# A decoder layer on eight cores: history held by tile, its room reused early, and the up product taken with standing tokens

## What was changed

On the long cores: (1) the history is held as `xh[tile][rounded, rest][k]` instead of two tensors over all its tokens, it is loaded and processed in parts of 4 and 3 tiles instead of 3.5 and 3.5; (2) two raw weight homes and three rounded-weight homes lie under the first tiles of the history, and are used as soon as the last history group (`vb`) is done with a tile, for two loads and three splits; (3) the gate `ga` is split like the other gates; (4) the up product is split with standing tokens, 512 features at a time, its result (tokens on the partitions) is turned by four transposes, and the turned features are split for the down product; the order of up, down and turns is new. The short cores take the new layout of the history, in one part as before.

The diff, cut to its core:

```diff
-PLAIN = (("ga",),)
+EARLY_SPLITS = (3, 5, 6)
+PAIRS = FF // 512
+MLP_SLOTS = (2, 3, 0, 1)
...
-EARLY = Shape(2, 3, 1)
-LATE = Shape(0, 7, 2)
+EARLY = Shape(2, 3, (3,))
+LATE = Shape(0, 7, (4, 3))
...
-             (("out", 1), 1): [("turn_x", 0), ("turn_x", 1)]}
+             (("out", 0), 1): [("turn_x", 0)], (("up", 0), 0): [("turn_x", 1)], (("up", 1), 1): [("turn_u", 0)]}
+    attention = len(parts)
+    parts += [(("up", p), i, 2) for i in range(2) for p in range(2)]
+    for p in range(2, PAIRS):
+        ups, downs = [(("up", p), i, 2) for i in range(2)], [(("down", j), 0, 1) for j in (2 * p - 2, 2 * p - 1)]
+        after[("down", 2 * p - 2), 0] = [("turn_u", p)]
+        if p == 2:
+            parts += ups[0:1] + [(("down", j), 0, 1) for j in (0, 1)] + ups[1:]
+            after[("down", 0), 0] = [("turn_u", 1)]
+        else:
+            parts += ups
+        parts += downs
+    parts += [(("down", j), 0, 1) for j in (2 * PAIRS - 2, 2 * PAIRS - 1)]
     first = len(units) + 2
-    splits = [("split_w", first + n) for n, (key, i, count) in enumerate(parts) if key not in PLAIN]
-
-    def split():
-        items.extend(splits[0:1])
-        del splits[0:1]
+    splits = [("split_w", first + n) for n in range(len(EARLY_SPLITS), len(parts))]
+
+    def split(last):
+        while splits and splits[0][1] <= first + last:
+            items.append(splits.pop(0))
 
     for p in range(2):
-        split()
+        split(len(EARLY_SPLITS) + p)
         units.append(("qb", p))
         items.append(("unit", len(units) - 1))
     for n, (key, i, count) in enumerate(parts):
-        if key not in PLAIN or n < 2:
-            split()
-        units.append((key[0] + "_w",) + key[1:] + (i,))
-        items.append(("plain" if key in PLAIN else "wide", key, i, count, first + n))
+        split(n + WIDE_SLOTS if n + WIDE_SLOTS < attention else n + WIDE_SLOTS - 1)
+        units.append((key[0] + "_w",) + key[1:] + ((i,) if key[0] != "down" else ()))
+        if key[0] == "down" and key[1] < 2 * PAIRS - 2:
+            items.append(("down_w", key[1], first + n, (0, 1)))
+        elif key[0] != "down":
+            items.append(("wide", key, i, count, first + n))
         items.extend(after.get((key, i), []))
         if n and parts[n - 1][0][0] == "br" and parts[n - 1][0][1] != c and parts[n - 1][0] != ("br", b, 1):
             items.append(("merge",) + parts[n - 1][0][1:])
         if key == ("br", b, 1):
             items.append(("merge", b, 1))
-    base = len(units)
-    order = [("up", 0), ("up", 1), ("down_w", 0), ("down_w", 1)]
-    order += [(name, j) for j in range(2, FF // 256) for name in ("up", "down_w")]
-    units.extend(order)
-    at = {x: base + n for n, x in enumerate(order)}
-    items.extend([("up_a", 0), ("up_a", 1), ("up_b", 0), ("split_w", at["down_w", 0]), ("u_split", 0),
-                  ("up_b", 1), ("split_w", at["down_w", 1]), ("u_split", 1)])
-    for j in range(2, FF // 256):
-        items.extend([("unit", at["up", j]), ("split_w", at["down_w", j]), ("u_split", j)])
-        if j < FF // 256 - 2:
-            items.append(("down_w", j - 2, at["down_w", j - 2], (0, 1)))
     for half in range(2):
-        items.extend([("down_w", j, at["down_w", j], (half,)) for j in range(FF // 256 - 4, FF // 256)])
+        items.extend([("down_w", j, len(units) - 2 * PAIRS + j, (half,)) for j in (2 * PAIRS - 2, 2 * PAIRS - 1)])
         items.append(("x2", half))
...
+                if t in EARLY_SPLITS:
+                    items.append(("split_w", len(units) + 2 + EARLY_SPLITS.index(t)))
...
-            xh_hi = sb(st, "xh_hi", [P, KT, HIST], F32R)
-            xh_lo = sb(st, "xh_lo", [P, KT, HIST], F32R)
+            xh = sb(st, "xh", [P, NH, 2, KT, P], F32R)
...
-                w_more = sb(st, "w_more", [P, EXTRA, UNIT])
-                wh = sb(st, "wh", [P, WIDE_SLOTS, UNIT], F32R)
+                    w_after_rest = sb(rest, "w_after_rest", [P, EXTRA - 2, UNIT], F32R)
+                w_after = sb(st, "w_after", [P, EXTRA - 2, UNIT])
+                wh_after = sb(st, "wh_after", [P, UNIT], F32R)
+                with ExitStack() as rest:
+                    w_tile_rest = sb(rest, "w_tile_rest", [P, 2, UNIT], F32R)
+                w_tile = sb(st, "w_tile", [P, 2, UNIT])
+                wh_tile = sb(st, "wh_tile", [P, 3, UNIT], F32R)
+                w_more, w_more_rest = [[x[:, 0, :], x[:, 1, :]] + [y[:, n, :] for n in range(EXTRA - 2)]
+                                       for x, y in ((w_tile, w_after), (w_tile_rest, w_after_rest))]
                 with ExitStack() as mlp:
                     hm = sb(mlp, "hm", [P, KT, T])
-                    u_hi, u_lo = [sb(mlp, n, [P, 4, 2, T], F32R) for n in ("u_hi", "u_lo")]
-                    ur, u_t = [sb(mlp, n, [P, 2, 2, T]) for n in ("ur", "u_t")]
+                    u_hi, u_lo = [sb(mlp, n, [P, 2, H, P], F32R) for n in ("u_hi", "u_lo")]
+                    ur, u_t = [sb(mlp, n, [P, H, P]) for n in ("ur", "u_t")]
...
+                if not ns and u - TAIL - SLOTS in (0, 1):
+                    sp.wait_ge(sem("job_done"), DONE["tile", "vb", u - TAIL - SLOTS] + 1)
+                if u == TAIL + SLOTS + (0 if ns else 2):
                     wait_hist_over(sp)
                 load_unit(u)
...
+                elif key[0] == "up":
+                    hi, lo = m_hi, m_lo
+                    pe.wait_ge(sem("hm_lo"), i + 1)
                 w_h, w_l = wide_halves(u, 4)
                 for k in range(4):
                     mm = product(bank(JOB[job]), hi[:, 4 * i + k, :], lo[:, 4 * i + k, :], w_h[:, k, :], w_l[:, k, :],
                                  i == 0 and k == 0, i == count - 1 and k == 3)
                 mm.then_inc(sem("wide_done"), 1)
...
             def down_w(it):
                 _, j, u, halves = it
-                n = WIDE[u]
+                n, p = WIDE[u], j // 2
                 pe.wait_ge(sem("wide_lo"), n + 1)
-                pe.wait_ge(sem("u_lo"), j + 1)
+                pe.wait_ge(sem("side_free"), SIDE["turn_u", p] + 1)
                 w_h, w_l = wide_halves(u, 2)
                 for half in halves:
                     for k in range(2):
                         c = slice(half * 512, (half + 1) * 512)
-                        mm = product(ps[:, 4 + half, :], u_hi[:, j % 4, k, :], u_lo[:, j % 4, k, :], w_h[:, k, c],
+                        f = j % 2 * 2 + k
+                        mm = product(ps[:, 4 + half, :], u_hi[:, p % 2, f, :], u_lo[:, p % 2, f, :], w_h[:, k, c],
                                      w_l[:, k, c], j == 0 and k == 0, j == FF // 256 - 1 and k == 1)
                 if len(halves) == 2:
...
+                elif kind == "turn_u":
+                    wait_evac(pe, ("wide", ("up", it[1])))
+                    side_done(it, turn_heads(u_t))
...
+                elif key[0] == "up":
+                    if key[1]:
+                        wait_evac(act, ("wide", ("up", key[1] - 1)))
+                    act.activation(ur[:, :, :], src.rearrange("p (h n) -> p h n", h=H), ACT.Relu).then_inc(sem("relu"), 1)
...
-                    if n == 0:
+                    if n < 3:
+                        wait_job(act, ("tile", "vb", n + 2))
+                    elif n == 3:
                         wait_hist_over(act)
                     act.wait_ge(sem(f"w_in{PLACE[u]}"), 16 * LOADS[u])
...
                 elif kind == "turn_x":
+                    act.wait_ge(sem("hm_made"), it[1] + 1)
+                    k = slice(4 * it[1], 4 * it[1] + 4)
+                    copy(m_hi[:, k, :], hm[:, k, :]).then_inc(sem("hm_hi"), 1)
                     act.wait_ge(sem("x1_made"), it[1] + 1)
                     square_sum(x1[:, it[1] * 512:(it[1] + 1) * 512], it[1])
                     if it[1]:
                         act.wait_ge(sem("eps_set"), 1)
                         root(eps[:, 1:2], "table_again")
-                elif kind == "u_split":
-                    j = it[1]
-                    wait_evac(act, ("unit", UNIT_AT["up", j]))
-                    if j >= 4:
-                        act.wait_ge(sem("wide_done"), WIDE[UNIT_AT["down_w", j - 4]] + 1)
-                    copy(u_hi[:, j % 4, :, :], u_t[:, j % 2, :, :]).then_inc(sem("u_hi"), 1)
+                elif kind == "turn_u":
+                    p = it[1]
+                    wait_side(act, it)
+                    if p >= 2:
+                        act.wait_ge(sem("wide_done"), WIDE[UNIT_AT["down_w", 2 * p - 3]] + 1)
+                    copy(u_hi[:, p % 2, :, :], heads(6)).then_inc(sem("u_hi"), 1)
...
+                if key[0] == "up":
+                    dve.wait_ge(sem("relu"), key[1] + 1)
+                    if key[1]:
+                        wait_side(dve, ("turn_u", key[1] - 1))
+                    evac(job, tt(u_t[:, :, :], src.rearrange("p (h n) -> p h n", h=H), ur[:, :, :], ALU.mult))
+                    return
...
                     k, c = slice(4 * it[1], 4 * it[1] + 4), PAR["norm_mlp"] + 4 * it[1]
```

(119 more changed lines are left out.)

21 lines of the change are left out of this document (7 added, 14 removed).

## The computation

```python
def trunk_layer(x, lw, norm_mix, norm_mlp, w_up, w_down, st):
    y, st_new = hybrid_mixer(rms_norm(x, norm_mix), lw, st)
    x = x + y
    hm = rms_norm(x, norm_mlp)
    x = x + jnp.square(jax.nn.relu(hm @ w_up)) @ w_down
    return x, st_new

# in hybrid_mixer: two recurrences over all earlier tokens (HGRN2, mLSTM), two convolutions,
    proj = h @ w_in
    (qa, fa, ia, ga, qb, kb, vb, ob, igb, fgb, bc, cc, xc, ad, gd, gates) = jnp.split(proj, _split_points(), axis=-1)
...
    branches = jnp.stack([o_a, o_b, o_c, o_d], axis=2)
    proj_br = jnp.einsum('btnc,ncd->btnd', branches, w_branch)
    gate = jax.nn.sigmoid(gates.reshape(bt, t, N_BRANCH, D_MODEL))
    merged = jnp.sum(gate * proj_br, axis=2)
    out = merged @ w_out
```

## Baseline

| | us |
|---|---|
| time, median of 3 | 507.64 (507.34 to 508.91) |
| the profiled execution | 506.64 |
| its span on the slowest core, core 5 | 504.9 |
| spans of the long cores 1, 3, 5, 7 | 502.7, 503.0, 504.9, 503.6 |
| spans of the short cores 0, 2, 4, 6 | 486.9, 487.8, 486.0, 487.2 |
| core 5: TensorE busy | 480.0 (95%) |
| core 5: VectorE busy, ScalarE busy | 302.5 (60%), 214.0 (42%) |
| core 5: TensorE's share of the chain that ended last | 66% |
| core 5, 376 to 403 us: TensorE busy, granted clock | 25.91 of 27.00, 0.89 |

### Its profile

The page is one execution under the profiler, slowest core; times in us unless marked ns, Lnnn a source line. Parts: engine busy times, 40 slices in busy tenths (PEclk is TensorE's granted clock), DMA queues, the critical chain, the costliest instruction groups (busy, mean ns, idle before and its releaser), DMA issues.

```text
span 504.9 us, 6809 instructions; the slowest of 8 cores (486.0 to 504.9 us)
## 1 busy us (share of the span) xinstructions
PE 480.0 (95%) x2772; PEld 418.9 (83%) x2772; DVE 302.5 (60%) x504; ACT 214.0 (42%) x274; POOL 1.3 (0%) x10
## 2 busy tenths in 40 slices
PE   4999999989999999999999999899969999999994
PEld 3999999977888988888888868677858899999983
DVE  1446975879986481632441388979993274444462
ACT  2246866781111302403011386669741453333331
POOL 0000000000000000000000000000000000000000
PEclk9999999989999999999999999999988999999998
DMA  8999800053000400080000799989996769899951
GB/s 205 345 369 339 298 1 0 1 178 156 0 1 0 156 12 1 0 321 14 0 1 1 260 399 416 363 293 351 384 388 241 268 217 312 327 348 294 356 120 47
DMA packets 18196, 98.26 MB, mean 195 GB/s; under 512 B 1860, under 2 KB 5836, under 8 KB 7280
## 3 DMA queue, kind: packets, MB, share of 16 engines
q1 hardware_dynamic: 18160, 97.77, 54.3%
HBM read 96.12 MB, written 1.64 MB: 194 GB/s over the span
## 4 chain that ended last, share of the span: by engine, by line
PE 66%; DVE 18%; ACT 7%; issue 4%; DMA 3%; SPq 0%; DVEq 0%; ACTq 0%
PE ps L712 19%; PE ps L718 12%; PE ps L719 12%; PE ps L720 12%; DVE w_rest L1521 3%; DVE w_more_rest_late L1521 3%; DVE w_lo_late L1521 2%; DMA w_raw<-in_wts 2%; DMA w_more_late<-in_wts 2%; ACT wh_late L1154 2%; PE ps L842 1%; DVE dec_late L1521 1%; PE ps L1000 1%; PE ps L987 1%; PE ps L975 1%
## 5 line engine op out<-in xcount | busy, mean ns | idle before, releaser
L718 PE MATMUL ps<-w_hi_late,xh_hi_late 128*128 128x512 f32 x168 | 68.2, 406 | 1.5 <-DVE w_lo_late L1521 1.5
L720 PE MATMUL ps<-w_hi_late,xh_lo_late 128*128 128x512 f32 x168 | 66.3, 394 | 0.0
L719 PE MATMUL ps<-w_lo_late,xh_hi_late 128*128 128x512 f32 x168 | 66.0, 393 | 0.0
L712 PE MATMUL ps<-xo,w_raw 128*128 128x128 f32 (+2 forms) x512 | 59.9, 278 | 0.0
L712 PEld LDWEIGHTS ps<-xo,w_raw 128*128 128x128 f32 x512 | 59.3, 191 | 0.4 <-issue 0.2
L1521 DVE TENSOR_TENSOR w_more_rest_late<-w_more_late,wh_late 128x2048 fp32r<-128x2048 f32 x21 | 48.0, 2290 | 19.3 <-ACT wh_late L1154 19.3
L1521 DVE TENSOR_TENSOR w_rest<-w_raw,wh_late 128x2048 fp32r<-128x2048 f32 x19 | 43.2, 2289 | 10.1 <-ACT wh_late L1154 10.1
L1154 ACT ACTIVATE wh_late<-w_more_late 128x2048 fp32r<-128x2048 f32 x21 | 39.9, 1912 | 10.6 <-DMA w_more_late<-in_wts 9.0
L718 PEld LDWEIGHTS ps<-w_hi_late,xh_hi_late 128*128 128x128 f32 x168 | 32.0, 191 | 8.3 <-issue 2.3
L720 PEld LDWEIGHTS ps<-w_hi_late,xh_lo_late 128*128 128x128 f32 x168 | 31.8, 189 | 7.0
L719 PEld LDWEIGHTS ps<-w_lo_late,xh_hi_late 128*128 128x128 f32 x168 | 32.1, 191 | 6.1
(11 more groups left out here) (345 smaller groups left out, 874.4 us busy)
## 6 DMA issues: line engine op xcount, KB each, us to landing
w_raw<-in_wts SPq DMA_DIRECT2D x50, 1024.0 KB, 8.3
w_more_late<-in_wts SPq DMA_DIRECT2D x35, 1024.0 KB, 8.6
xh_raw_late<-in_x_hist SPq DMA_DIRECT2D x4, 896.0 KB, 12.1
w_raw<-in_wts SPq DMA_DIRECT2D x4, 256.0 KB, 8.5
xo<-in_x_own SPq DMA_DIRECT2D x2, 350.0 KB, 6.1
x_late<-in_x_tok SPq DMA_DIRECT2D x1, 512.0 KB, 8.5
g_fin_late<-in_g_fin SPq DMA_DIRECT2D x1, 512.0 KB, 9.4
out_y_t<-hm_late SPq DMA_DIRECT2D x2, 256.0 KB
```

Of the source, the lines that this page charges most:

```text
L712: mm = pe.matmul(bank(JOB[it])[:, x * n:(x + 1) * n], w[:, k, x * P:(x + 1) * P], src[:, k, 0:n], start=k == 0, stop=k == nk - 1)
L718: pe.matmul(out, lh, rh, start=first, stop=False)
L719: pe.matmul(out, lh, rl, start=False, stop=False)
L720: return pe.matmul(out, ll, rh, start=False, stop=last)
```

## On the chip

Change in run time: +0.28%.

| | before | after |
|---|---|---|
| time, median (20 executions before, 19 after), us | 506.87 | 508.63 |
| ratio, 95% interval | | 1.0028 (1.0014 to 1.0041) |
| profiled execution, us | 506.64 | 507.97 |
| spans of the long cores 1, 3, 5, 7 | 502.7, 503.0, 504.9, 503.6 | 503.3, 503.2, 506.1, 505.3 |
| spans of the short cores | 486.0 to 487.8 | 482.2 to 486.2 |

A twentieth execution of the changed kernel took 573.75 us, with a granted clock of 0.81 to 0.84 on cores 0 to 3, and is left out of the median and the ratio.

A forecast was written before the change was run, and what follows sets the result against it. The long cores, with TensorE busy nearly throughout, were taken to set the end. The terms 9.3 + 1.3 + 3.5 - 2 - 1 = 11 us off gave 496.5 us, range 491 to 502.

The forecast's parts named there:

- The long cores bound the time, with 17 us of room down to the short ones: Whole kernel: the odd (long) cores set the end, and the even (short) cores bound any gain at about 17 us.
- The plain up product becomes cheaper by 9.3 us on the path: Up product: sixteen units at 3.57 us become sixteen at 2.77 plus eight turns of 0.44, 57.1 to 47.8 us.
- 2 us of stalls from VectorE and transfers: Up and down products: VectorE has little room and weights must come at 365 GB/s, so 2 us are lost.
- The gate `ga` saves 1.3 us: One gate's two plain units, 3.44 us each, become 2.77 each when split: 1.3 us off.
- 3.5 us from the early lead in the gate stage and from turns hidden behind matmuls: Gate stage: one split won, idle time filled by a deeper lead, turns before the up product hidden: 3.5 us gained.
- The early splits delay the history's small steps by 1 us: Last history group: splits placed there may delay the group's own small steps, costing 1 us.
- The 4 + 3 halves of the history are neutral: History: processing the tiles in halves of 4 and 3 neither gains nor costs time.
- The rival that was named: All 32 units paced by transfers and VectorE in series, 3.4 us each: 16 us more, about 512; slower given 0.04.

## Afterwards

### Why the prediction was wrong

The prediction was 496.5 us (491 to 502), and the kernel took 508.6 us, against 506.9 before: a loss of 0.3% where a gain of 2% was forecast.

**The cause of the outcome.** The change takes 7.4 us of work off TensorE and puts 40 us on VectorE (302.5 to 342.5 us busy) and 33 on ScalarE, all on core 5. Both have the room on average, but this work, the splits of weights (ScalarE rounds a unit, VectorE makes its rest), was put ahead of short steps that TensorE waits for, and each of these engines takes its work in the listed order. In the last history group (the weights `vb` over seven tiles of earlier tokens) two splits stand ahead of a level step, a short step of the HGRN2 product that TensorE needs: the group's last six tiles grew from 45.5 to 49.7 us on three of the long cores (51.3 on core 5). Where the up product begins, splits stand ahead of the residual, the turned norm and the first up result: 5.6 us of waits on core 5, 7.0 on core 1. Moving the three early splits behind the level step, with no work changed, gave 502.69 us. Leaving out VectorE's half of seven splits at the start of the up product gave 502.81. Both together gave 497.75. So the order is shown to be the cause in the history. At the up product VectorE's share of the splits is shown to be the cause; that another order would do there is argued from the timeline, and wasn't tried. The Trainium skill, page "PSUM — Partial Sum Buffer", section "Engine vs sequencer instructions", says that the queues of ScalarE, VectorE and GpSimd are strictly first in, first out; the trace agrees: VectorE stood idle for 3.76 us ahead of a split whose ScalarE half wasn't done, with the level step behind it. VectorE's load in that stage was light even so. Before the change it was busy for 17.3 of 60 us (core 5, the fourth figure):

```profile
220.00:280.00 60.00, 60.00 (x342) 51.29 (x341) 17.27 (x43) 9.63 (x14) 0.00 (x0) 1.00 0.13 51
```

**The steps, one by one.**

- *The long cores bound the time, with 17 us of room down to the short ones.* Right: the slowest short core stayed at least 18.7 us ahead.
- *The plain up product becomes cheaper by 9.3 us on the path.* Right as a rate: a pair of up and down units takes 11.58 us (the turns from 432.95 to 467.70 us are three pairs apart) against 12.7 before and 11.5 forecast. Wrong as a sum: from the first turn of the branches to the end, only 2.9 us came off. This step failed, as it took a saving of TensorE's work for a saving of time. The first pair has a chain that the steady ones hide: out product, residual, turn, norm, rounding and rest, product, relu, square, turn, rounding and rest. The plain up product didn't need the rounding and rest of the norm, nor those of its weights. TensorE's waits in that stretch, without the one ahead of its first turn, grew from 1.5 to 7.0 us on core 1. With seven rests left out they were 2.2 us, and 8.4 us came off on core 1 against the kernel before.
- *2 us of stalls from VectorE and transfers.* Mis-sized and in the wrong place. There were 5.6 us of waits on VectorE at the start of the up product on core 5, and 7.0 on core 1. With seven rests left out that stretch was shorter by 5.5 us on core 1, where the clock had stayed full through these waits, and by 6.8 on core 5, where two of them were followed by half clock. The demand on the transfers was sized rightly, at 365 GB/s: in the steady part, 432 to 480 us, 359 flowed with the DMA engines 99% busy. It cost nothing that the runs show, as TensorE was busy for all of these 48 us, but by that share there is hardly any room left.
- *The gate `ga` saves 1.3 us.* Right in size, with help: the stretch that holds it, from the end of the history to the mLSTM state, became shorter by 1.3 us on core 1 and 2.0 on core 5. But 0.6 of it hangs on the early splits, since the stretch took 16.9 us without and 16.35 with them.
- *3.5 us from the early lead in the gate stage and from turns hidden behind matmuls.* Failed: the gate stage took 78.13 us before and 78.12 after on core 1. It is bound by VectorE's chain of splits and gate products, and starts anew at the mLSTM normalisation, whose short steps stand ahead of the next splits in both kernels, so a lead of three splits is gone by then: behind them VectorE idles for 1.19 us on core 1 until ScalarE has rounded the next unit, before as after. (That the lead is lost at this point is read from the timeline, and wasn't tried.) Without the early splits the stage took 78.8 us, so they earn 0.7 us there, which only makes up for what the rest of the change adds. The turns were not hidden either; two of TensorE's new waits on core 5 end in one.
- *The early splits delay the history's small steps by 1 us.* The right mechanism, mis-sized: 4.15 us, and 5.8 on core 5. The 1 us was given without a sum. What counts is how long one split stands ahead of the step: its ScalarE half began just as the level step came due, so the step waited for the whole split (1.92 + 2.29 = 4.2 us) and ran at 251.70 instead of 247.72. TensorE had other work for about 2 us of these 4.0 and waited for the other 1.86. The second such split caused a wait of 1.83, and the two are 3.7 of the 4.15 us.
- *The 4 + 3 halves of the history are neutral.* Within 0.6 us: the mark before the first early split comes 0.3 to 0.6 us later, which is not told apart from the spread of the starts.

The rival that was named, transfers and VectorE in series pacing all 32 units at 3.4 us each, isn't what happened: the steady pace was 11.58 us for four units and a turn, 2.9 us a unit.

With the splits behind the level step and seven rests left out, 497.75 us comes near the 496.5 that were forecast, but not by the same sum. The 3.5 us of the gate stage are missing, and the 1 us of delay is gone. What is left of the forecast is 9.3 + 1.3 - 2 = 8.6 us, and 9.0 came off.

### What to carry to other kernels

When work is moved to an engine with spare time, find in its order the short steps that the busy engine waits for, and put the long piece behind them; the average load of 29% hid a loss of 4 us here, and one line moved gave it back. Compare the length of the moved piece, its releaser's half included, with the slack between the moment a short step can run and the moment the busy engine needs it: here 4.0 us of delay against 2 us of slack. Read a rate of transfers in the steady part alone, as an average with the slow start hides how full they are. A cheaper product saves its rate only after its first result is through: count the chain at its start on its own, above all where the new form adds a rounding and a rest between every two steps.

### What the runs showed of the hardware

A short wait can cost TensorE its clock, and the same wait need not cost the same on two cores, nor on one core in two kernels. After the first wait in the history on core 5 of the changed kernel, 1.86 us, TensorE ran at half rate for most of 4 us (matmuls of 512 columns 0.43 us apart, then 0.23 again):

```profile
254.00:258.00 4.00, 4.00 (x16) 3.33 (x15) 1.45 (x4) 0.00 (x0) 0.00 (x0) 0.62 0.00 0
396.00:401.00 5.00, 4.80 (x16) 3.89 (x17) 1.77 (x4) 3.04 (x4) 0.00 (x0) 0.66 0.66 264
417.00:421.00 4.00, 4.00 (x12) 3.13 (x12) 4.00 (x4) 2.42 (x3) 0.00 (x0) 0.57 0.56 223
```

These windows of after, core 5, are the stretches behind the waits of 1.86, 2.11 and 2.56 us, and 0.57 to 0.66 is a mix of 0.5 (1.2 GHz) and 1 (2.4 GHz). Core 1 had these three waits too in the same execution (1.9, 2.1 and 2.6 us), and its clock stayed full through all of them (windows of core 1 of after):

```profile
248.00:262.00 14.00, 12.14 (x72) 10.32 (x71) 7.18 (x14) 2.64 (x3) 0.00 (x0) 1.00 0.00 1
...
390.00:425.00 35.00, 28.04 (x127) 21.59 (x126) 26.67 (x20) 22.09 (x21) 0.00 (x0) 1.00 0.78 270
```

Core 5 has 0.88 and 0.90 in these two windows, and cores 3 and 7 have 1.00 in both. That is why the history stretch took 51.3 us on core 5 and 49.7 on the other three. It isn't a trait of core 5: in the kernel with seven rests left out, whose history part is the same, all four long cores waited 1.9 us again, and it was cores 3 and 7 that fell to 0.88 and took 51.3 us, while cores 1 and 5 kept 1.00 and took 49.7 (windows of that kernel, core 1 and then core 3):

```profile
248.00:262.00 14.00, 12.14 (x68) 10.21 (x67) 7.64 (x15) 2.01 (x3) 0.00 (x0) 1.00 0.00 1
```

```profile
248.00:262.00 14.00, 12.13 (x65) 10.29 (x64) 7.00 (x14) 3.07 (x4) 0.00 (x0) 0.88 0.00 0
```

The Trainium skill, page "TensorE: Matmul & The Clock Gate", section "What's actually happening", says that the gate goes by how busy the engine has been recently. The falls on core 5, each behind a wait, agree with it; what made the other cores keep their clock at the same waits, no run here shows.
